# A late ring of eight split halves, a fourth key block in plain fp32, probabilities returned tile by tile, and a last unit in two halves

## The chip, the cores and the metric

The kernel runs on the 8 cores of one Trainium2 chip. Each core computes 64 of the 512 tokens: core c owns every eighth token, in reverse order. All cores read the same weights. The metric is the device time of the slowest core in microseconds.

## The reference

One layer of a decoder (SEQ 512, D_MODEL 2048, 16 heads of 128, D_FF 8192), all in float32:

```
h = RMSNorm(x);  proj = h @ w_in                    # q, k, v of three head groups
out_a = dilated_attention(qa, ka, va)               # 6 heads, three patterns (window, dilation)
out_b = diff_attention(qb, kb, vb)                  # 4 heads, two softmax maps, p0 - lam * p1
out_c = stick_breaking_attention(qc, kc, vc)        # 6 heads, sigmoid breaks
x = x + concat(out_a, out_b, out_c) @ w_out
h = RMSNorm(x);  x = x + relu(h @ w_mlp_in)**2 @ w_mlp_out
return RMSNorm(x)
```

## The kernel before, in words

**Units and slots.** All large operands come in units of 128 x 2048 fp32 (1 MB): `wqb`, `wqac` (query weights), `xb`, `xt` (x transposed), `wk`, `xk` (x by keys), `wv`, `wo`, `up`, `down`. SP issues the 212 units in one fixed order into 12 slots: 8 in the tile `raw` and 4 more inside `work`. Before a unit's DMA, `slot_free` waits until the slot's former unit is used up. For a unit that is split this is the DVE semaphore `s_lo`; SP waits in order, so one wait holds up all later loads.

**Split halves.** A half is 128 x 1024. `split` on ACT makes its rounded fp32r part (L536), `split` on DVE the remainder (L844). TensorE multiplies both parts; in `three` a product of two split operands takes three fp32r matmuls (hi x hi, hi x lo, lo x hi). Weight halves go into a ring of four (`w_parts`), x halves into a ring of two (`x_parts`). A half is overwritten only when its product is done (`MULTIPLIED`). ACT and DVE follow a written program: a split stands at a fixed place between their other operations.

**Score stage.** The kernel does not form keys. It carries the queries through the key weights (`carry(r)`, plain fp32 matmuls on raw `wk` tiles), ACT and DVE scale and split the result (`carried_hi`, `carried_lo`), and `add_scores(r)` multiplies it with x for four key blocks b = 0 to 3. Since the queries are spread over the sequence, block b needs only SEEN[b] = 64, 48, 32, 16 of them. The 48 steps are 16 for group B, 16 for A (r from 16), 16 for C (r from 32); s = r - 16. `carry(r + 2)` stands behind `add_scores(r)`.

**Return of the probabilities.** Softmax rows of tiles 4 to 6 (group A) are made on ACT (`softmax_rows_hi`, s = 24, 25, 27) and DVE (`softmax_rows_lo`, s = 25, 26, 28). TensorE turns them back to keys in `a_back_to_keys` at s = 28 (blocks 0, 3) and s = 29 (blocks 1, 2), for all three tiles at once.

**Weigh stage.** 32 steps: `weigh(n)` multiplies the probabilities of four key blocks with `xk`, `project(n - 2)` multiplies with `wv`. Then comes `wo` (16 units), and the MLP: 16 chunks of 4 `up` and 4 `down` units. Around `wo` stand the residual, the norm and their short chains through all engines.

Of the kernel before, what the change touches and what calls it, by code (L numbers as in the profile page):

```python
# [46 lines left out]
TILES = 7  # L47
# [18 lines left out]
SPLIT_RING = 4  # L66
# [89 lines left out]
def build(nc, wqb, wqac, xb, wk, wv, wo, w_up, w_down, x_t, x_k, x_own, x_own_t, g_attn, g_final, bias_in, smalls, out):  # L156
    ctx = ExitStack()
    with ctx:
# [51 lines left out]
        q_rows = work[:, 0:2048]  # L210
        zc, tc = work[:, 7168:8128], work[:, 8128:9088]
# [24 lines left out]
        lam_v = given[:, 49:305].rearrange("p (n c) -> p n c", n=4)  # L236
        small = sb("small", [P, 128])
# [78 lines left out]
        s_sc = sem("block_scores_added")  # L316
        s_kss = sem("key_sums_in_psum")
# [37 lines left out]
        s_relu, s_rsq, s_hh, s_hid = sem("relu_made"), sem("relu_squared"), sem("hidden_hi"), sem("hidden_lo")  # L355
        s_gfin = sem("g_final_loaded")
# [19 lines left out]
        def parts_of(half):  # L376
# [6 lines left out]
            return w_parts[:, w % SPLIT_RING, :, :], W_ORDER[w - SPLIT_RING] if w >= SPLIT_RING else None  # L383
# [71 lines left out]
        def _(sp):  # L455
# [16 lines left out]
            for u, (kind, i) in enumerate(UNITS):  # L472
# [5 lines left out]
                if u == EXTRA_FIRST[2]:  # L478
                    sp.wait_ge(s_pl[2], 4)
# [40 lines left out]
        def _(act):  # L520
            done = [0]

            def split(count):

                for _ in range(count):
# [3 lines left out]
                    if u == 0:  # L529
                        act.wait_ge(s_first[h], 16)  # L530
                    else:
# [75 lines left out]
            def b_probs_hi(b):  # L607
                act.wait_ge(s_backb, 2 * (b // 2) + 2)
                for i in range(PASSES):
                    nc.scalar.activation(probs(p_hi, i, b, (6, 0)[i], 2), b_back(b)[:, 2 * i:2 * i + 2, :], ACT.Copy,  # L610
                                         scale=key_rstd[:, b:b + 1]).then_inc(s_ph[1], 1)

            def a_probs_hi(b):
                act.wait_ge(s_backa, 1 if b in (0, 3) else 2)
                nc.scalar.activation(probs(p_hi, 0, b, 0, 6), a_back(b), ACT.Copy, scale=key_rstd[:, b:b + 1])\
# [98 lines left out]
            for n in range(WEIGHS):  # L714
# [29 lines left out]
                if n == 12:  # L744
                    act.wait_ge(s_pe, 1)
                    nc.scalar.preload_act_table(ACT.Sqrt)
                    for b in range(NB):
                        nc.scalar.activation(probs(p_hi, 1, b, 2, 6), c_cols(tc, b), ACT.Copy,
# [8 lines left out]
            split(4)  # L757
# [842 lines left out]
```

## Time and profile before

| | |
|---|---|
| Median of 3 runs | 755.21 us (754.18 to 779.26) |
| Profiled execution | 755.13 us, span of its slowest core (3) 753.4 us |
| Spans of cores 0 to 7 | 740.5, 750.3, 743.4, 753.4, 752.8, 745.8, 749.0, 741.2 us |
| PE / DVE / ACT busy on core 3 | 650.1 / 583.1 / 515.8 us |
| DMA on core 3 | 227.70 MB, queue 1 busy 88.0% of 16 engines' span |
| Chain that ended last | DMA 41%, PE 40%, DVE 11%, ACT 5% |

Times are from the first instruction of the core. Busy PE counts the modelled length of each matmul, and matmuls overlap, so for the cost of a matmul the distance from one start to the next is the number to read. A releaser is what ended an engine's wait.

### The profile page before, as it was taken

What the parts mean: (1) busy time and instruction counts of PE and PEld (TensorE: products, weight loads), DVE (VectorE), ACT (ScalarE), POOL (GpSimd) and SP (SyncE); (2) the same over time, 40 slices, a digit from 0 to 9 for tenths busy, and PEclk for the clock granted to TensorE, in tenths of its full rate; (3) what the DMA queues carried; (4) which work ended last, traced back from release to release, by engine and by line L of the source; (5) the groups of instructions that cost most, each with busy time, mean ns of one, the idle gap of its engine ahead of it and who ended that gap; (6) DMA issues with size and microseconds to landing.
All of it is one profiled execution on the core that took longest, in us unless ns stands there. A gap on an engine that the chain in (4) does not pass through costs nothing.

```text
span 753.4 us, 9055 instructions; the slowest of 8 cores (740.5 to 753.4 us)
## 1 busy us (share of the span) xinstructions
PE 650.1 (86%) x3362; PEld 502.7 (67%) x3362; DVE 583.1 (77%) x645; ACT 515.8 (68%) x640; POOL 4.9 (1%) x13
## 2 busy tenths in 40 slices
PE   4899999999999999979679999887787787777775
PEld 2688899999999989856456666554444444544542
DVE  3597845758449798879798999977787877778786
ACT  4687724646367868768588999776666677767674
POOL 0000010000000000000000000000000000000000
PEclk9999999999789999999889999999999999999999
DMA  8999999875945687679989999999999999999992
GB/s 255 341 334 344 316 277 339 284 263 185 317 184 202 248 277 279 243 279 326 363 272 328 346 339 346 318 341 339 344 340 323 344 345 344 334 335 344 338 363 50
DMA packets 32683, 227.70 MB, mean 302 GB/s; under 512 B 3728, under 2 KB 3856, under 8 KB 5440
## 3 DMA queue, kind: packets, MB, share of 16 engines
q1 hardware_dynamic: 31648, 225.10, 88.0%
q10 hardware_dynamic: 992, 2.03, 1.2%
q8 instruction: 27, 0.44, 0.3%
q14 instruction: 16, 0.13, 0.1%
HBM read 226.53 MB, written 0.58 MB: 301 GB/s over the span
## 4 chain that ended last, share of the span: by engine, by line
DMA 41%; PE 40%; DVE 11%; ACT 5%; issue 2%; SPq 1%; ACTq 0%; DVEq 0%
PE bank L1163 40%; DMA work<-w_down 13%; DMA raw<-w_down 13%; DMA raw<-w_up 9%; DVE w_parts L844 7%; DMA raw<-x_t 3%; ACT w_parts L536 3%; DMA raw<-wqb 2%; DVE x_parts L844 1%; ACT x_parts L536 1%; DVE work L1107 0%; PE bank L1263 0%; SPq L489 0%; DVE carried_ring L1028 0%; DVE work L865 0%
## 5 line engine op out<-in xcount | busy, mean ns | idle before, releaser
L844 DVE TENSOR_TENSOR w_parts<-raw,w_parts 128x1024 fp32r<-128x1024 f32 x250 | 296.4, 1221 | 60.2 <-ACT w_parts L536 59.6
L536 ACT ACTIVATE w_parts<-raw 128x1024 fp32r<-128x1024 f32 x250 | 253.7, 1053 | 78.2 <-DMA raw<-w_down 29.2
L1163 PE MATMUL bank<-w_parts,own_stationary 128*128 128x512 f32 x768 | 224.1, 428 | 44.3 <-DVE w_parts L844 44.0
L1163 PEld LDWEIGHTS bank<-w_parts,own_stationary 128*128 128x128 f32 x768 | 137.3, 196 | 123.6 <-DVE w_parts L844 95.6
L1163 PE MATMUL bank<-w_parts,hidden 128*128 128x512 f32 x512 | 146.3, 419 | 31.5 <-DVE w_parts L844 28.1
L1163 PEld LDWEIGHTS bank<-w_parts,hidden 128*128 128x128 f32 x512 | 88.5, 190 | 83.7 <-DVE w_parts L844 68.9
L844 DVE TENSOR_TENSOR w_parts<-work,w_parts 128x1024 fp32r<-128x1024 f32 x102 | 120.6, 1220 | 21.0 <-ACT w_parts L536 20.7
L536 ACT ACTIVATE w_parts<-work 128x1024 fp32r<-128x1024 f32 x102 | 103.9, 1053 | 31.7 <-DMA work<-w_down 13.9
L1163 PE MATMUL bank<-carried_ring,x_parts 128*128 128x384 f32 (+6 forms) x576 | 93.3, 313 | 1.3 <-DVE carried_ring L850 1.3
L1163 PEld LDWEIGHTS bank<-carried_ring,x_parts 128*128 128x128 f32 x576 | 88.2, 198 | 5.2 <-DVE carried_ring L850 1.9
L543 ACT ACTIVATE carried_ring<-bank,small 128x384 fp32r<-128x384 f32 (+1 forms) x48 | 29.5, 614 | 59.1 <-PE bank L1163 59.0
L1163 PE MATMUL bank<-probs_hi,x_parts 128*128 128x512 f32 (+3 forms) x256 | 62.4, 317 | 2.2 <-issue 1.1
L850 DVE SCALAR_TENSOR_TENSOR carried_ring<-bank,small,carried_ring 128x384 fp32r<-128x384 f32 (+1 forms) x48 | 31.6, 659 | 40.2 <-ACT carried_ring L543 39.9
L844 DVE TENSOR_TENSOR x_parts<-raw,x_parts 128x1024 fp32r<-128x1024 f32 x30 | 36.7, 1222 | 16.4 <-ACT x_parts L536 16.1
L1163 PEld LDWEIGHTS bank<-probs_hi,x_parts 128*128 128x128 f32 x256 | 45.5, 189 | 5.4 <-issue 1.3
L1163 PE MATMUL bank<-q_of_a_and_c,raw 128*128 128x64 f32 x352 | 47.0, 286 | 0.0
L1163 PEld LDWEIGHTS bank<-q_of_a_and_c,raw 128*128 128x128 f32 x352 | 44.2, 202 | 0.0
L1163 PE MATMUL bank<-probs_lo,x_parts 128*128 128x512 f32 (+3 forms) x128 | 41.3, 323 | 0.0
L536 ACT ACTIVATE x_parts<-raw 128x1024 fp32r<-128x1024 f32 x30 | 31.6, 1054 | 9.4 <-DMA raw<-x_t 6.7
L1163 PE MATMUL bank<-w_parts,carried_ring 128*128 128x256 f32 x256 | 36.8, 287 | 0.7 <-DVE work L1001 0.7
L723 ACT ACTIVATE carried_ring<-bank,small 128x512 fp32r<-128x512 f32 x32 | 22.0, 689 | 16.7 <-PE bank L1163 16.7
L1163 PEld LDWEIGHTS bank<-w_parts,carried_ring 128*128 128x128 f32 x256 | 32.3, 189 | 0.8 <-issue 0.8
(157 smaller groups left out, 402.6 us busy)
## 6 DMA issues: line engine op xcount, KB each, us to landing
raw<-w_up SPq DMA_DIRECT2D x43, 1024.0 KB, 33.0
raw<-w_down SPq DMA_DIRECT2D x42, 1024.0 KB, 32.4
work<-w_down SPq DMA_DIRECT2D x22, 1024.0 KB, 32.4
work<-w_up SPq DMA_DIRECT2D x21, 1024.0 KB, 33.3
raw<-wv SPq DMA_DIRECT2D x13, 1024.0 KB, 6.3
raw<-wqac SPq DMA_DIRECT2D x12, 1024.0 KB, 21.7
raw<-wk SPq DMA_DIRECT2D x11, 1024.0 KB, 22.7
raw<-wo SPq DMA_DIRECT2D x11, 1024.0 KB, 7.0
```

The costliest lines, as they stand in the source:

```text
L536: nc.scalar.activation(parts[:, 0, :], raw_half(half), ACT.Copy).then_inc(s_hi, 1)
L543: nc.scalar.activation(carried[:, r % CARRIED_RING, 0, 0:width(r)], bank[4 + r % 2][:, 0:width(r)], ACT.Copy, scale=ga[:, r % NK:r % NK + ...
L723: nc.scalar.activation(weighted[:, n % Y_RING, :, 0, :], by_query(bank[Y_BANK[n % Y_RING]][:, :]), ACT.Copy, scale=ga[:, n % NK:n % NK + 1 ...
L844: nc.vector.tensor_tensor(parts[:, 1, :], src, parts[:, 0, :].bitcast(F32), ALU.subtract)\
L850: nc.vector.scalar_tensor_tensor(lo, bank[4 + r % 2][:, 0:width(r)], ga[:, r % NK:r % NK + 1], hi.bitcast(F32), ALU.mult, ALU.subtract).th ...
L1163: return nc.tensor.matmul(o, a, b, start=start, stop=True, skip_group_check=True)
```

## The change

Five edits:

1. **Late ring.** From the fifth `wo` half on, a weight half goes to one of eight places: the four of `w_parts`, the two of `x_parts`, and the first 2048 columns of `probs_hi` and `probs_lo`. The programs of ACT and DVE split 8 halves instead of 4 behind the second set of output halves, and skip four splits in the first half of the MLP's fourth pass (`LEAD_GIVEN_UP`), so that the lead is back at 4.
2. **Fourth key block in fp32.** For groups A and C in `add_scores`, and in `weigh`, block 3 is one plain fp32 matmul of raw x with an unsplit operand. ACT writes this operand with one more activation per step in the scores (`carried_last`), and into `probs_last` in place of `probs_hi` in the weigh stage. Four DVE remainders for block 3 go. Raw `xt` and `xk` units are now read by TensorE, so SP also waits for `s_sc` or `s_y` before it reuses their slots.
3. **A probabilities** return in three steps, tile by tile, at s = 27, 28, 29.
4. **Last unit** (`down`, 63) is loaded by two DMAs of 512 KB with a semaphore each.
5. `final_sum(1)` stands one half earlier in TensorE's last pass.

```diff
+            late = w - W_NUM["wo", 0, 0]
+            if late < SPLIT_RING:
+                return w_parts[:, w % SPLIT_RING, :, :], W_ORDER[w - SPLIT_RING] if w >= SPLIT_RING else None
+            place = (w_parts[:, 0, :, :], w_parts[:, 1, :, :], w_parts[:, 2, :, :], w_parts[:, 3, :, :],
+                     x_parts[:, 0, :, :], x_parts[:, 1, :, :], *probs_parts)[late % LATE_RING]
+            return place, W_ORDER[w - LATE_RING] if late >= LATE_RING else ("xk", NK // 2 - 1, 1)
...
+                    if kind == "xt" and i >= 4:
+                        sp.wait_ge(s_sc, 4 * i + 4)
+                    if kind == "xk":
+                        sp.wait_ge(s_y, 4 * i + 4)
...
+                if u == len(UNITS) - 1:
+                    for part in range(2):
+                        cols = slice(1024 * part, 1024 * part + 1024)
+                        sp.dma_start(raw_of(u)[:, cols], w_down[i][:, cols]).then_inc(s_last[part], 16)
+                    continue
...
+                if r >= NK:
+                    nc.scalar.activation(carried_last[:, r % CARRIED_RING, :, :],
+                                         bank[4 + r % 2][:, 0:width(r)].rearrange("p (m q) -> p m q", q=NQ)[:, :, 0:SEEN[3]],
+                                         ACT.Copy, scale=ga[:, r % NK:r % NK + 1]).then_inc(s_c3, 1)
...
             out_halves(1)
-            split(4)
+            split(8)
             mixed_hi(1)
             split(4)
...
-                    if (n > 0 or h >= 4) and done[0] < len(ORDER):
+                    if (n > 0 or h >= 4) and not (n == LEAD_GIVEN_UP and h < 4) and done[0] < len(ORDER):
...
+                    if b == 3 and r >= NK:
+                        pe.wait_ge(s_c3, r - NK + 1)
+                        last = mm(score_psum(g, b), raw_half(("xt", r // 4, r // 2 % 2))[:, keys],
+                                  carried_last[:, r % CARRIED_RING, :, :], False)
+                        continue
...
-                if s == 28:
-                    pe.wait_ge(s_el, TILES)
-                    a_back_to_keys((0, 3))
-                if s == 29:
-                    pe.wait_ge(s_pl[1], 8)
-                    a_back_to_keys((1, 2))
+                if s in (27, 28, 29):
+                    if s == 27:
+                        pe.wait_ge(s_pl[1], 6)
+                        pe.wait_ge(s_ph[1], 8)
+                    a_back_to_keys(s - 27)
...
+                    if b == 3:
+                        last = mm(o[:, :, 0:SEEN[b]], raw_half(("xk", 4 * i + fb // 4, fb // 2 % 2))[:, block_cols],
+                                  probs_last[:, i, :, :], False)
+                        continue
...
-                    if n == len(MLP) - 1 and h in (4, 6):
-                        final_sum((h - 4) // 2)
+                    if n == len(MLP) - 1 and h in (4, 5):
+                        final_sum(h - 4)
```

The first place is TensorE's row around s = 28, before the change (`own_stationary` and `hidden` hold the two parts of the softmax rows, `ident_r` the identity, `carried_ring,x_parts` are the scores, `q_of_a_and_c,raw` is a carry):

```order
L1163 MATMUL bank<-carried_ring,x_parts 128x96 x3
L1163 MATMUL bank<-q_of_a_and_c,raw 128x64 x6
L1163 MATMUL bank<-ident_r,own_stationary 128x128
L1163 MATMUL bank<-ident_r,hidden 128x128
L1163 MATMUL bank<-ident_r,own_stationary 128x128
L1163 MATMUL bank<-ident_r,hidden 128x128
L1163 MATMUL bank<-ident_r,own_stationary 128x128
L1163 MATMUL bank<-ident_r,softplus_and_softmax_lo 128x128
```

The same engine at s = 29 in the changed kernel, with the end of the step ahead of it:

```order
L1197 MATMUL bank<-carried_ring,x_parts 128x192 x3
L1197 MATMUL bank<-work 128x96
L1197 MATMUL bank<-q_of_a_and_c,raw 128x64 x6
L1197 MATMUL bank<-ident_r,own_stationary 128x128
L1197 MATMUL bank<-ident_r,softplus_and_softmax_lo 128x128
L1197 MATMUL bank<-ident_r,own_stationary 128x96
L1197 MATMUL bank<-ident_r,softplus_and_softmax_lo 128x96
L1197 MATMUL bank<-ident_r,own_stationary 128x64
L1197 MATMUL bank<-ident_r,softplus_and_softmax_lo 128x64
```

Before, the tile whose remainder lies in `softplus_and_softmax_lo` (the last one made) is read at s = 28; now it is read at s = 29, one step later. The three matmuls of block 3 have become one matmul on `work` (the place of `carried_last`), and its stationary operand is raw x.

The second place is DVE behind the weigh stage (L1001 adds the output halves, L1009 makes a remainder of the mixed heads, L1014 and L1018 are a head norm), before:

```order
L1001 TENSOR_TENSOR work<-bank,work 128x256 x4
L844 TENSOR_TENSOR w_parts<-raw,w_parts 128x1024 x4
L1009 TENSOR_TENSOR own_stationary<-bank,own_stationary 128x6x64
L844 TENSOR_TENSOR w_parts<-raw,w_parts 128x1024 x4
L1014 RECIPROCAL work<-work 128x128
```

and now:

```order
L1035 TENSOR_TENSOR work<-bank,work 128x256 x4
L878 TENSOR_TENSOR w_parts<-raw,w_parts 128x1024 x2
L878 TENSOR_TENSOR x_parts<-raw,x_parts 128x1024 x2
L878 TENSOR_TENSOR probs_hi<-raw,probs_hi 128x1024
L878 TENSOR_TENSOR probs_lo<-raw,probs_lo 128x1024
L878 TENSOR_TENSOR w_parts<-raw,w_parts 128x1024 x2
L1043 TENSOR_TENSOR own_stationary<-bank,own_stationary 128x6x64
```

Eight splits instead of four stand ahead of the mixed heads' remainder.

## Rows read from the trace of the kernel before

**Rows 1.** Cores: span and mean granted clock.
```profile
core 3: 753.4 us, clock 0.970
core 6: 749.0 us, clock 0.976
```
**Rows 2.** Chain that ended last: start us, us, what.
```profile
704.34 34.84 DMA work<-w_down
```
**Rows 3.** Windows of core 3: PE, PEld, DVE, ACT, POOL busy, PEclk, DMA share, GB/s.
```profile
195.00:216.00 21.00, 20.39 (x101) 20.21 (x100) 6.70 (x11) 5.22 (x10) 0.00 (x0) 0.59 0.79 259
216.00:316.00 100.00, 96.63 (x678) 91.71 (x677) 83.78 (x101) 76.58 (x100) 0.00 (x0) 1.00 0.69 251
313.00:390.00 77.00, 62.70 (x272) 45.01 (x271) 67.34 (x72) 56.92 (x72) 0.00 (x0) 0.93 0.86 297
390.00:740.00 350.00, 286.27 (x1080) 180.58 (x1078) 290.00 (x273) 258.24 (x285) 0.00 (x0) 0.99 0.99 335
```
**Rows 4.** Timeline of core 3, TensorE from step s = 27 to the weigh stage.
```profile
192.12 1.77 PE L1163 MATMUL bank<-carried_ring,x_parts 128*128 128x384 f32 x12
...
195.85 0.33 PE L1163 MATMUL bank<-ident_r,own_stationary 128*128 128x128 f32 x1 [0.61 <-DVE softplus_and_softmax_lo L898]
...
215.62 0.46 PE L1163 MATMUL bank<-probs_hi,x_parts 128*128 128x512 f32 x1
```
**Rows 5.** The same two step starts on core 6, and its window.
```profile
191.49 1.77 PE L1163 MATMUL bank<-carried_ring,x_parts 128*128 128x384 f32 x12
...
207.65 0.48 PE L1163 MATMUL bank<-probs_hi,x_parts 128*128 128x512 f32 x1 [0.50 <-issue]
...
195.00:216.00 21.00, 19.21 (x142) 18.52 (x143) 10.36 (x15) 11.85 (x21) 0.00 (x0) 1.00 0.96 309
```
**Rows 6.** Timeline of TensorE, a score step's end and a carry of group B.
```profile
150.21 0.77 PE L1163 MATMUL bank<-carried_ring,x_parts 128*128 128x192 f32 x6
150.81 0.40 PE L1163 MATMUL bank<-q_of_a_and_c,raw 128*128 128x64 f32 x2
...
62.22 1.10 PE L1163 MATMUL bank<-q_of_b,raw 128*128 128x128 f32 x8
63.08 2.09 PE L1163 MATMUL bank<-w_parts,own_stationary 128*128 128x512 f32 x8
```
**Rows 7.** Timeline of TensorE, end of one weigh step.
```profile
304.40 0.28 PE L1163 MATMUL bank<-probs_lo,x_parts 128*128 128x128 f32 x1
304.51 0.27 PE L1163 MATMUL bank<-probs_hi,x_parts 128*128 128x128 f32 x1
```
**Rows 8.** The chain between two stretches of TensorE in the weigh stage.
```profile
258.40 1.14 ACT probs_hi L748 x3
...
273.61 1.43 PE bank L1163 x9
```
**Rows 9.** Timeline, score step r = 41: its carry through ACT, DVE, TensorE.
```profile
183.55 0.58 ACT L543 ACTIVATE carried_ring<-bank,small 128x384 fp32r<-128x384 f32 x1 [0.79 <-PE bank L1163]
185.09 0.61 DVE L850 SCALAR_TENSOR_TENSOR carried_ring<-bank,small,carried_ring 128x384 fp32r<-128x384 f32 x1
186.26 1.04 PE L1163 MATMUL bank<-carried_ring,x_parts 128*128 128x384 f32 x5
```
**Rows 10.** Timeline at the end of the weigh stage: SP's issues, TensorE, DVE.
```profile
304.89 0.33 SPq L489 DMA_DIRECT2D work<-wo  x1
306.03 0.33 SPq L489 DMA_DIRECT2D raw<-wo  x1
...
313.18 3.08 PE L1163 MATMUL bank<-w_parts,carried_ring 128*128 128x256 f32 x24
...
325.15 0.56 DVE L1009 TENSOR_TENSOR own_stationary<-bank,own_stationary 128x384 fp32r<-128x384 f32 x1 [2.03 <-ACT work L702]
```
**Rows 11.** Timeline of the tail, DVE and TensorE.
```profile
740.29 2.36 DVE L844 TENSOR_TENSOR w_parts<-work,w_parts 128x1024 fp32r<-128x1024 f32 x2 [0.46 <-ACT w_parts L536]
...
743.70 1.20 PE L1163 MATMUL bank<-w_parts,hidden 128*128 128x512 f32 x4
```

More of the change, by code:

```diff
@@ L65 @@
 RAW_RING, EXTRA = 8, 4
-SPLIT_RING = 4
+SPLIT_RING, LATE_RING = 4, 8
+LEAD_GIVEN_UP = 3
 Y_RING = 3
@@ L210, in build @@
         q_rows = work[:, 0:2048]
+        carried_last = work[:, 7168:7456].rearrange("p (s m q) -> p s m q", s=CARRIED_RING, m=MAPS)
         zc, tc = work[:, 7168:8128], work[:, 8128:9088]
@@ L236, in build @@
         lam_v = given[:, 49:305].rearrange("p (n c) -> p n c", n=4)
+        probs_last = given[:, 49:305].rearrange("p (i h q) -> p i h q", i=PASSES, h=PASS_HEADS)
         small = sb("small", [P, 128])
@@ L609, in b_probs_hi @@
                 for i in range(PASSES):
-                    nc.scalar.activation(probs(p_hi, i, b, (6, 0)[i], 2), b_back(b)[:, 2 * i:2 * i + 2, :], ACT.Copy,
-                                         scale=key_rstd[:, b:b + 1]).then_inc(s_ph[1], 1)
+                    first = (6, 0)[i]
+                    nc.scalar.activation(probs(p_hi, i, b, first, 2) if b < 3 else probs_last[:, i, first:first + 2, :],
+                                         b_back(b)[:, 2 * i:2 * i + 2, :],
+                                         ACT.Copy, scale=key_rstd[:, b:b + 1]).then_inc(s_ph[1], 1)
             def a_probs_hi(b):
-                act.wait_ge(s_backa, 1 if b in (0, 3) else 2)
-                nc.scalar.activation(probs(p_hi, 0, b, 0, 6), a_back(b), ACT.Copy, scale=key_rstd[:, b:b + 1])\
+                act.wait_ge(s_backa, 3)
+                nc.scalar.activation(probs(p_hi, 0, b, 0, 6) if b < 3 else probs_last[:, 0, 0:6, :], a_back(b), ACT.Copy, scale=key_rstd[:, b:b + 1])\
                     .then_inc(s_ph[0], 1)
@@ L747, in _ @@
                     for b in range(NB):
-                        nc.scalar.activation(probs(p_hi, 1, b, 2, 6), c_cols(tc, b), ACT.Copy,
+                        nc.scalar.activation(probs(p_hi, 1, b, 2, 6) if b < 3 else probs_last[:, 1, 2:8, :],
+                                             c_cols(tc, b), ACT.Copy,
                                              scale=key_rstd[:, b:b + 1]).then_inc(s_ph[2], 1)
@@ L975, in _ @@
                 if s in (20, 23):
-                    for b in ((0, 1) if s == 20 else (2, 3)):
+                    for b in ((0, 1) if s == 20 else (2,)):
                         b_probs_lo(b)
@@ L990, in _ @@
                 if s in (30, 31):
-                    for b in ((0, 3) if s == 30 else (1, 2)):
+                    for b in ((0,) if s == 30 else (1, 2)):
                         a_probs_lo(b)
@@ L1056, in _ @@
                 if n == 13:
-                    for b in range(NB):
+                    for b in range(3):
                         dve.wait_ge(s_ph[2], b + 1)
@@ L1068, in _ @@
             add_out_halves(1)
-            split(4)
+            split(8)
             mixed_lo(1)
@@ L1128, in _ @@
                 for h in range(8):
-                    if (n > 0 or h >= 4) and done[0] < len(ORDER):
+                    if (n > 0 or h >= 4) and not (n == LEAD_GIVEN_UP and h < 4) and done[0] < len(ORDER):
                         split(1)
@@ L1297, in c_sums, with a_back_to_keys @@
                 last.then_inc(s_tri, 1)
-            def a_back_to_keys(blocks):
-                for b in blocks:
-                    for t in range(3):
-                        for i, part in enumerate(softmax_rows(TILES_B + t, b)):
-                            last = mm(a_back(b)[:, 2 * t:2 * t + 2, :], part,
-                                      ident_r[:, :].rearrange("p (h q) -> p h q", h=2)[:, :, 0:SEEN[b]], i == 0)
+            def a_back_to_keys(t):
+                pe.wait_ge(s_el, TILES_B + t + 1)
+                for b in range(NB):
+                    for i, part in enumerate(softmax_rows(TILES_B + t, b)):
+                        last = mm(a_back(b)[:, 2 * t:2 * t + 2, :], part,
+                                  ident_r[:, :].rearrange("p (h q) -> p h q", h=2)[:, :, 0:SEEN[b]], i == 0)
                 last.then_inc(s_backa, 1)
```

18 lines of the change are left out of this document (13 added, 5 removed).

## The prediction
> **What bounds the kernel now.** I read the cores first, then the chain of waits, then the windows by stage, then the timeline at the places that the change touches. Core 3 ends last at 753.4 us, core 6 took 749.0 us [rows 1]. The profiled execution took 755.13 us, so 1.7 us lie outside the span, and it agrees with the median of 755.21 us; the sum below is made against 755.1 us.
>
> The end of the chain is a load that took 34.84 us from issue to landing [rows 2]: it stood in a queue of about eleven loads, since one megabyte at 335 GB/s takes 1.049 / 0.335 = 3.1 us. From 390 to 740 us the DMA share is 0.99 and the rate 335 GB/s [rows 3]. There no engine's speed matters. A unit must land before it can be used, and all bytes still to move at 390 us set the end. The engines set the end only before that, through idle DMA: the share is 0.69 from 216 to 316 us and 0.86 from 313 to 390 us [rows 3]. In those stretches the slots are full, a load waits for a slot, and slots come free as fast as TensorE (96.6 of 100 us busy from 216 to 316 us) and DVE (67.3 of 77 us from 313 to 390 us) use up units. So a microsecond saved on TensorE before 313 us brings all later loads forward by one, up to the point where DMA is saturated. That is the frame for every term: what does it do to the time at which DMA becomes saturated, and to the bytes left then?
>
> **The A probabilities (edit 3).** At s = 28 TensorE is idle for 0.61 us behind DVE's remainder of the last tile [rows 4]; I count 0.8 us with the gap that two matmuls keep anyway. In the changed order that tile is read one step later, behind twelve more score matmuls, a carry and eight returns, so it is ready well ahead. No work is added: 24 matmuls before, 24 now. I take 0.8 us, between 0.6 and 0.8 us. The larger part is the clock. On core 3 the granted clock averages 0.59 from 195 to 216 us, on core 6 it stays at 1.00, and both do the same work [rows 3, 5]: 1.2 GHz for most of the window on one, 2.4 GHz on the other. From the start of step 27 to the first weigh matmul core 3 needs 215.62 - 192.12 = 23.5 us, core 6 needs 207.65 - 191.49 = 16.2 us [rows 4, 5]. The fall costs 7.3 us, and ahead of it stands the idle time on TensorE. If the idle time goes, I expect the fall to go: 7.3 us on core 3, nothing on core 6. Bounds: 0 (it comes for another reason) and 7.3.
>
> The Trainium skill (TensorE: Matmul & The Clock Gate, Terms) puts the penalty at the throttled time times one minus the granted ratio. By it the 0.41 that is missing in 21 us would be 8.6 us, 1.3 us more than the two cores' difference; the measured difference decides, since small matmuls here are not slowed in full proportion.
>
> **The fourth key block (edit 2).** In a score step the last six small fp32r matmuls take 150.81 - 150.21 = 0.60 us, 0.10 each [rows 6], so block 3 costs 0.30 us. Its replacement is one plain fp32 matmul of 96 columns. The trace has no such form with 96 columns, but a carry of group B is plain fp32 with 128 columns: four of them, eight records, take 63.08 - 62.22 = 0.86 us, 0.215 us for one matmul [rows 6]. Saved: 0.085 us a step, 32 steps, 2.7 us. In a weigh step block 3 has 128 columns and 0.11 us from start to start [rows 7], three of them 0.33 us; saved 0.33 - 0.215 = 0.115 us. But between 258.40 and 273.61 us the chain runs on ACT and DVE and not on TensorE [rows 8]; there, about five of the 32 steps, a faster TensorE gains nothing: 27 x 0.115 = 3.1, and since the first of three starts closer to its forerunner I take 2.7 us. Bounds for both together: 2 us if each saving is 0.06, 6.5 us if all is kept.
>
> ACT's added activation per score step: it can be no dearer than the 384-column form next to it, 0.58 us, and it stands ahead of it in the chain carry, ACT, DVE, TensorE [rows 9]. It costs nothing where the remainder is ready early enough. The tightest step that I found in group C has DVE done at 185.70 and TensorE starting at 186.26: 0.56 us of cover [rows 9]. I take 0; if the cover goes, one such step costs some tenths. DVE loses four remainders, also covered.
>
> **The slots that are held longer.** SP now waits until the last raw `xt` or `xk` unit is multiplied, not only split. In the score and weigh stages units wait in the slots well ahead of use, so this costs nothing, but at the end it moves bytes. The loads of `wo` 9 and 10 were issued at 304.89 and 306.03 us, one of them into the slot of the last `xk` unit [rows 10]. Now both wait for the last weigh step, which ends at 313.18 us. Two units that had landed by 313 us are then still to move: 2 x 3.1 = 6.3 us of debt.
>
> **The late ring (edit 1).** Against that: from 313 to 390 us DMA is idle for 0.14 x 77 = 10.8 us [rows 3]. DVE frees the slots there, and it stands idle for 2.03 us behind ACT's copy of the mixed heads, because the ring of four left it nothing to split [rows 10]. Four more halves ahead of that point fill this, and the next slots come free 2 to 5 us earlier. With three loads queued at 313 us and a unit freed about every 2.4 us (two remainders, 2.36 us [rows 11]) against 3.1 us to move one, DMA should be saturated from 313 us on. I leave 1 us of idle time: 10.8 - 6.3 - 1 = 3.5 us. Bounds: 0 and 10.8 us. The four splits given up in the fourth pass lie where loads are saturated and cost nothing.
>
> **The tail (edits 4 and 5).** After the last unit DVE makes both remainders in 2.36 us from 740.29, and TensorE starts the second half's product at 743.70 us, behind a sum [rows 11]. With the first half landed some 1.5 us earlier, the second half's remainder is ready about 1.15 us sooner, at 741.5, and the sum stands ahead of it. Saved at most 743.7 - 741.6 = 2.1 us, at least one remainder, 1.1 us; I take 1.8 us. The Trainium skill (DMA: Bandwidth & Descriptors, Anatomy of one DMA) gives each DMA a fixed cost of about 2.0 us beside its bytes. If that were paid once more by the second half, this term would be nil. The queue of eleven loads runs at a share of 0.99 [rows 3], so here I take fixed costs to overlap.
>
> **Sum.** Core 3: 0.8 + 7.3 + 2.7 + 2.7 + 3.5 + 1.8 = 18.8, to 734.6 us. Core 6, without the clock's part: 11.5, to 737.5 us. The slowest core is then one like core 6, and with 1.7 us outside the span the time is 739.2; I say 739 us, 2.1% less. A program of eight cores ends with the unluckiest of them, so the gain of the whole is 16 us, not 19.
>
> **Rivals.**
>
> *The hold eats the ring.* SP waits in order, so each of the last `xk` units can stop loads into free slots, and the debt at 313 us may be three or four units and not two. At 3.1 us each the ring's term is gone and a little more. For it: DMA idles at a share of 0.69 already before 316 us [rows 3], so slots are what loads wait for. Against it: the late saturation leaves 10.8 us to pay it from. Time: 739 + 4 to 6 = 744 us.
>
> *The clock falls all the same.* Score steps are short matmuls, and the fall may follow another short gap of the step or come one stage later. Then one core in eight keeps the 7.3 us: 753.4 - 11.5 + 1.7 = 744, or if a core like 6 has it, 749.0 - 11.5 + 7.3 + 1.7 = 746.5 us. For it: core 6 went through the same order of work without a fall [rows 5], so the gap may not be the whole cause.
>
> *Slower: the added activation stops TensorE.* Place: `add_scores` of a step in which ACT already has a split and a softmax row. Price: with 0.58 us added against 0.56 us of cover [rows 9], TensorE waits; from 0.56 us on every such step pays. Ten such steps at 0.3 us are 3 us, harmless; but each gap of that length may bring a clock fall of 7.3 us, as at s = 28. It decides if four or more falls come on one core: 739 + 4 x 7.3 + 3 = 771 us. Against it: most steps have far more cover than this one, and 96 columns should cost much less than 384.
>
> *The ring does nothing.* The fifth half goes to a place that is only free when the weigh stage is over, and ACT and DVE keep their written order, so DVE may just be busy at the same rate. It was idle for little of that stretch. Then 739 + 3.5 = 742.5 us, from 737.5 + 3.5 + 1.7.
>
> **Chances.** The forecast as it stands 0.50 (734 to 740 us); hold or idle ring 0.25 (742 to 746); clock falls elsewhere 0.15 (744 to 748); slower 0.07; something that helps more, 0.03. A difference of 2% is about what a measurement can tell from no change: below 740.1 us is faster, above 770.3 us slower. Faster 0.50, within 2% 0.45, slower 0.05. The range from 732 to 750 us leaves out the slow rival and a little on the other side: the low end is the forecast with the ring's full 10.8 us on every core, the high end the second rival with no tail gain and half of the fp32 gain. The likeliest case's own range is 734 to 742 us.
>
> **What would show it.** The gap at s = 28 gone and the granted clock at 1.00 on all cores from 190 to 210 us; score steps of 2.85 us and weigh steps of 2.75 us; the end of core 3's weigh stage, 313.18 + 3.08 = 316.3 us now [rows 10], about 13.5 us earlier; DMA share above 0.97 from then on; issue of `wo` 9 right behind the last weigh step; the last product about 2 us after the last landing. The prediction is wrong if plain fp32 at 96 or 128 columns takes over 0.3 us, if the clock falls in the score stage, or if DMA idles behind 310 us.

## The result and the profile after

The changed kernel took 747.19 us (median of 9, 744.63 to 766.49), the kernel before in the same session 756.75 us (752.12 to 792.45). The ratio is 0.9889, 95% interval 0.9855 to 0.9924: about 8.4 us (1.1%) faster, where the forecast was 739 us and 16 us faster. Measured again beside the first experiments the ratio was 0.9855 (0.9822 to 0.9887), 10.9 us. The two intervals overlap. Some executions, 766.49 and 792.45 us among them, are in a slower state of the chip, and all ratios and means below leave them out.

The cores of the changed kernel, span and mean granted clock:

```profile
core 0: 740.9 us, clock 0.944
...
core 3: 735.1 us, clock 0.977
core 4: 745.1 us, clock 0.939
...
core 6: 736.7 us, clock 0.981
```

Core 3 was forecast at 734.6 us and core 6 at 737.5 us; both came out within a microsecond. That was luck: cores 0 and 2, which had no clock fall near 195 us before either, stayed where they were (740.5 to 740.9 and 743.4 to 743.2 us), though the sum forecasts 11.5 us for any such core. The slowest is now core 4. Which core is slowest changes from run to run: core 6 of the changed kernel ended between 731.3 and 741.9 us in six runs. So besides the slowest core I use the **mean of the eight cores** below. It was 747.0 us in the profile before and 739.5 us after.

TensorE of core 3 at the third step of the return, which answers to [rows 4]; columns are start us, us, engine, line, operation, tiles, count, and in brackets the idle time before and its releaser:

```profile
194.30 1.48 PE L1197 MATMUL bank<-q_of_a_and_c,raw 128*128 128x64 f32 x12
195.59 0.31 PE L1197 MATMUL bank<-ident_r,own_stationary 128*128 128x128 f32 x1
195.73 0.27 PE L1197 MATMUL bank<-ident_r,softplus_and_softmax_lo 128*128 128x128 f32 x1
```

No row has a bracket: the idle time is gone. The next row is the same core's window, with [rows 3] for comparison:

```profile
190.00:210.00 20.00, 18.16 (x134) 17.28 (x133) 10.72 (x14) 12.05 (x23) 0.00 (x0) 1.00 0.91 286
```

The granted clock is 1.00, where it was 0.59. No core of the changed kernel falls there. Now the stages by windows of core 3 (columns as in [rows 3]: busy PE, PEld, DVE, ACT, POOL, then PEclk, DMA share, GB/s):

```profile
195.00:305.00 110.00, 103.92 (x714) 97.69 (x713) 90.18 (x112) 83.65 (x115) 0.00 (x0) 1.00 0.76 255
305.00:390.00 85.00, 68.63 (x276) 51.59 (x277) 77.31 (x79) 63.40 (x81) 0.00 (x0) 0.88 1.00 339
400.00:700.00 300.00, 246.79 (x934) 155.89 (x932) 247.05 (x232) 220.19 (x245) 0.00 (x0) 0.99 1.00 339
```

From 305 us on DMA is saturated, as forecast (in the trace of before this window reads 0.86 and 299 GB/s on core 3). But the window ahead of it moves less than the five cores that reached the weigh stage first did before: 255 against 264 to 269 GB/s. The table shows where the microseconds are, as means over the eight cores of the profiled runs:

| | before | after | gain |
|---|---|---|---|
| start of the first `wo` product, us | 310.5 | 302.8 | 7.7 |
| last landing, us | 733.3 | 726.6 | 6.7 |
| from there to the end, us | 13.7 | 12.9 | 0.8 |

"Last landing" is, here and below, the end of the last 8 KB packet on the core. It belongs to the small load of the final norm's weights, which SP issues right behind the last unit; the semaphore of the last unit itself comes 0.6 to 0.8 us earlier (732.5 and 726.0 us in the two profiles).

The engines arrive at `wo` 7.7 us earlier, and the ring adds nothing to that by the end.

### The profile page after: what moved, and what is told of

The parts are those of the page before. It is cut to its first block, busy times and chain, and to the rows that moved or that the text cites. A ratio compares the mean times of both kernels' runs of the same rounds, so it can differ in the third digit from the quotient of the medians.

```text
span 745.1 us, 8976 instructions; the slowest of 8 cores (735.1 to 745.1 us)
## 1 busy us (share of the span) xinstructions
PE 644.0 (86%) x3298; PEld 507.7 (68%) x3298; DVE 581.9 (78%) x641; ACT 519.9 (70%) x672; POOL 4.9 (1%) x13
## 4 chain that ended last, share of the span: by engine, by line
DMA 48%; PE 28%; DVE 17%; ACT 4%; issue 2%; SPq 1%; ACTq 0%; DVEq 0%
PE bank L1197 28%; DMA raw<-w_down 18%; DMA raw<-w_up 9%; DMA work<-w_down 9%; DVE w_parts L878 7%; DMA raw<-wqac 6%; DVE x_parts L878 4%; DMA raw<-x_t 4%; DMA raw<-wqb 2%; DVE probs_hi L878 2%; DVE probs_lo L878 2%; ACT w_parts L562 1%; ACT x_parts L562 1%; DVE work L1141 0%; ACT probs_hi L562 0%
## 5 line engine op out<-in xcount | busy, mean ns | idle before, releaser
L878 DVE TENSOR_TENSOR w_parts<-raw,w_parts 128x1024 fp32r<-128x1024 f32 x154 | 184.0, 1220 | 38.0 <-ACT w_parts L562 37.9
L562 ACT ACTIVATE w_parts<-raw 128x1024 fp32r<-128x1024 f32 x154 | 156.0, 1052 | 45.3 <-DMA raw<-w_down 15.9
L1197 PE MATMUL bank<-w_parts,own_stationary 128*128 128x512 f32 x448 | 132.1, 436 | 27.9 <-DVE w_parts L878 27.5
L1197 PEld LDWEIGHTS bank<-w_parts,own_stationary 128*128 128x128 f32 x448 | 85.2, 205 | 68.3 <-DVE w_parts L878 47.8
L878 DVE TENSOR_TENSOR x_parts<-raw,x_parts 128x1024 fp32r<-128x1024 f32 x78 | 93.3, 1221 | 24.6 <-ACT x_parts L562 23.8
L1197 PE MATMUL bank<-w_parts,hidden 128*128 128x512 f32 x256 | 77.1, 444 | 19.6 <-DVE w_parts L878 16.2
L1197 PE MATMUL bank<-carried_ring,x_parts 128*128 128x384 f32 (+4 forms) x480 | 80.6, 314 | 1.5 <-DVE carried_ring L884 1.4
L878 DVE TENSOR_TENSOR w_parts<-work,w_parts 128x1024 fp32r<-128x1024 f32 x54 | 64.4, 1221 | 13.2 <-ACT w_parts L562 13.2
L1197 PE MATMUL bank<-probs_hi,x_parts 128*128 128x512 f32 (+2 forms) x192 | 53.5, 340 | 3.2 <-issue 2.0
L1197 PE MATMUL bank<-x_parts,own_stationary 128*128 128x512 f32 x160 | 49.5, 452 | 0.8 <-DVE x_parts L878 0.6
```

The costliest lines, as they stand in the source:

```text
L562: nc.scalar.activation(parts[:, 0, :], raw_half(half), ACT.Copy).then_inc(s_hi, 1)
L878: nc.vector.tensor_tensor(parts[:, 1, :], src, parts[:, 0, :].bitcast(F32), ALU.subtract)\
L1197: return nc.tensor.matmul(o, a, b, start=start, stop=True, skip_group_check=True)
```

## The experiments

"Mean" is the mean of the eight cores, and "slowest" the slowest core, both averaged over a kernel's runs; the standard error is 0.2 to 0.7 us for means and 0.2 to 1.1 us for the slowest. Each of the three groups ran on a chip of its own, with the kernel before beside it: mean 745.9, 747.1, 746.9 and slowest 751.8, 752.3, 752.6 us. So a difference of two kernels from different groups carries up to 1.2 us that may be the chip's. Where this matters I also give the difference of their gains over the kernel before, each on its own chip.

### First group: the change with one part undone

**The change once more.**

> The changed kernel once more, as the measure for the three beside it. Expected 747 us (745 to 749), mean of the eight core spans 739.5 (738 to 741), and the two marks that the explanation rests on: last large transfer landed at 726.6 us on the mean of the cores, DMA share 1.00 from about 305 us on.

741.99 us, ratio 0.9855. Mean 736.8, slowest 740.8, last landing 724.2 us: somewhat better than expected on all three, on a chip whose saturated rate was 341 and not 339 GB/s. This is the reference for the comparisons below.

**Ring of four.**

> The change without the ring of eight: the late weights again have four places and the lead as before; fp32 block, holds, return by tiles and halved last unit stay. Theory A (the transfers set the end, and the ring gives back what the holds took): without the ring the queue idles again between 305 and 390 us as in the kernel before, about 7 us of its time at full share, so the last landing is 6 to 8 us later than 726.6 and the time 753 to 755. Theory B (the ring moves transfers earlier, but at a saturated rate that gives nothing): last landing within 1.5 us of 726.6 and the time 746 to 749. The prediction's own term (3.5 us net of a 6.3 us debt) asks for 10 us, 757.

```diff
-            if late < SPLIT_RING:
+            if True:
-            split(8)
+            split(4)
-LEAD_GIVEN_UP = 3
+LEAD_GIVEN_UP = -1
```

744.45 us, ratio 0.9864 (0.9830 to 0.9898). Mean 737.9, slowest 741.3, last landing 726.4 us. The ring is worth 1.1 us of the mean. Theory A, with 6 to 8 us, and the prediction's 10 us fall; theory B is nearest, though the landing is 2.1 us later than in the repeat and the time below its range, as that of the repeat is.

**Without the fp32 block and without its holds.**

> The change without its fp32 block: block 3 is again three products with its remainders made, and the two holds on the transfers of the score and weigh stages, which only the fp32 product needs, are gone; ring of eight, return by tiles and halved last unit stay. Theory A (the holds delay units that the ring cannot make up, since from 305 us on the queue is full): the queue moves more before 305 us (265 GB/s instead of 253 between 195 and 305), the last landing is 3 to 6 us earlier than 726.6 and the time 741 to 744, although the weigh stage ends about 4 us later on PE. Theory C (the products saved matter more than the hold): last landing 1 to 3 us later, 748 to 751.

```diff
-                    if kind == "xt" and i >= 4:
-                        sp.wait_ge(s_sc, 4 * i + 4)
-                    if kind == "xk":
-                        sp.wait_ge(s_y, 4 * i + 4)
...
-                    if b == 3 and r >= NK:
...
-                    if b == 3:
```

743.58 us, ratio 0.9867 (0.9842 to 0.9892). Mean 738.1, slowest 741.8. The rate between 195 and 305 us rose to 267 GB/s as theory A said. The time lies in its range only because the repeat of the change was itself at 742; against that, this kernel is 1.3 us slower in the mean and lands at 724.9 instead of 724.2 us. Theory A falls in this form, theory C is nearest.

**The old return.**

> The change with the return of the A probabilities put back as it was before, in two parts behind the last softmax remainder at the 28th and 29th score step; all the rest stays. The idle before step 28 and the fall of the granted clock behind it come back on some cores (about 195 to 212 us). Theory D (the return carries most of the gain): slowest core 6 to 9 us later, 753 to 756, the mean of the core spans 3 to 5 later. Theory A: the cores with the fall lose 7 us of PE time in a stage where the transfers wait for PE, and the ring cannot give this back as the queue is full behind it: the slowest core +4 to +8, cores without a fall within 1.5 us of the changed kernel. Rival E (the ring's slack absorbs it): within 2 us of 747 on every core.

```diff
-                if s in (27, 28, 29):
...
-                    a_back_to_keys(s - 27)
+                if s == 28:
+                    pe.wait_ge(s_el, TILES)
+                    a_back_to_keys((0, 3))
+                if s == 29:
...
+                    a_back_to_keys((1, 2))
```

748.05 us, ratio 0.9919 (0.9893 to 0.9946). Slowest 745.4, so 4.6 us more than the change; mean 740.2, 3.4 more. Rival E falls and theory A's range holds; D's range is missed on the slowest core and met on the mean. The idle time is back; here on core 3, then on core 2, and it is 0.94 or 0.95 us on all eight:

```profile
192.42 0.33 PE L1197 MATMUL bank<-ident_r,own_stationary 128*128 128x128 f32 x1 [0.95 <-DVE softplus_and_softmax_lo L932]
```
```profile
191.79 0.33 PE L1197 MATMUL bank<-ident_r,own_stationary 128*128 128x128 f32 x1 [0.94 <-DVE softplus_and_softmax_lo L932]
```

and the windows behind it, core 3 and then core 2:

```profile
190.00:212.00 22.00, 21.05 (x107) 20.92 (x106) 7.71 (x11) 6.21 (x14) 0.00 (x0) 0.61 0.80 268
```
```profile
190.00:212.00 22.00, 19.23 (x140) 18.20 (x140) 11.36 (x14) 12.82 (x23) 0.00 (x0) 1.00 0.86 287
```

Both cores have the same idle time, and only one has the fall to 1.2 GHz. It fell on three of the eight cores (3, 4, 5). With the idle time it can fall; without it, it fell there on none of the 96 cores of the twelve other profiles. Cores 3 and 4 reached the weigh stage at 211.7 and 212.1 us, the five cores without a fall at 204.9 us on average: 7.0 us for 17.1 us at half clock. The Trainium skill (TensorE: Matmul & The Clock Gate, Terms) would make that, as an estimate, 17.1 x 0.5 = 8.5 us; as in the kernel before, the measured loss is smaller.

What the first group left: without the ring the gain is nearly whole, without the fp32 block too. Either the two do the same thing, or neither does anything.

### Second group: both undone, the holds alone, one load, places by release

**Neither ring nor fp32 block** (both edits above undone).

> The change with neither the ring of eight nor the fp32 block (so no holds): return by tiles and halved last unit alone. With both it was 0.9855 of the kernel before, without the ring 0.9864, without the fp32 block 0.9867. Theory S (the two are substitutes: each alone fills the idle transfer time between 305 and 390 us, and behind 390 us the queue is full anyway): without both, the share there falls back to 0.88, the last landing is 3 to 5 us later than without one of them, ratio 0.990 to 0.992 (about 748). Theory N (neither matters, the gain beyond the return comes from the end of the program): ratio 0.985 to 0.988, as with either of them.

747.3 us, ratio 0.9904 (0.9866 to 0.9942). Mean 742.0, slowest 745.0, last landing 729.3 us. Theory S holds. The four kernels make a square, in means:

| | no fp32 block, no holds | fp32 block and holds |
|---|---|---|
| ring of four | 742.0 | 737.9 |
| ring of eight | 738.1 | 736.8 |

Either edit alone gives 4 us; the second gives 1.1 to 1.3 more. The corner with neither is from another chip than the three others. By gains over the kernel before (5.1, 8.0, 7.7 and 9.0 us in the order of the rows) either edit alone gives 2.6 to 2.9 us. Here are the windows of core 3 that show it, the kernel with neither and then the one without the fp32 block:

```profile
195.00:305.00 110.00, 106.09 (x752) 101.08 (x751) 88.85 (x109) 80.66 (x109) 0.00 (x0) 1.00 0.84 269
305.00:390.00 85.00, 67.48 (x275) 49.36 (x275) 72.30 (x78) 61.00 (x78) 0.00 (x0) 0.90 0.91 298
```
```profile
305.00:390.00 85.00, 67.64 (x282) 50.59 (x281) 77.10 (x82) 63.80 (x83) 0.00 (x0) 0.90 0.97 323
```

**The holds alone.** The two `wait_ge` lines are put into the kernel with neither, where nothing needs them.

> The kernel 'neither' with the two holds on the transfers of the score and weigh stages put in, although nothing needs them there: the price of the holds by themselves. Theory A (a debt of two units, forecast 6.3 us): 1 to 2 MB fewer by 305 us; the idle of 305 to 390 us takes it back when there is no ring, so of 4 us (253 instead of 265 GB/s over 110 us) no more than 1 is left, within 1.5 us of 'neither'. If the debt stays until the end, 4 to 6 us slower than 'neither'.

748.07 us, ratio 0.9917 (0.9886 to 0.9947). Mean 742.5, 0.5 us more than without. Core 3:

```profile
195.00:305.00 110.00, 106.11 (x752) 101.08 (x752) 88.78 (x109) 80.69 (x108) 0.00 (x0) 1.00 0.78 248
305.00:390.00 85.00, 68.21 (x271) 50.49 (x270) 72.06 (x77) 60.14 (x77) 0.00 (x0) 0.88 0.97 323
```

The first row is 21 GB/s poorer than with neither, the second 25 GB/s richer, and the work on TensorE is the same. Nearly all of it is lost in the first 35 us. Here are the windows from 195 to 230 and from 230 to 305 us with neither, and then with the holds:

```profile
195.00:230.00 35.00, 33.42 (x243) 32.11 (x242) 24.44 (x32) 25.65 (x36) 0.00 (x0) 1.00 0.81 272
230.00:305.00 75.00, 72.67 (x511) 68.97 (x510) 64.41 (x79) 55.01 (x74) 0.00 (x0) 1.00 0.85 267
```
```profile
195.00:230.00 35.00, 33.42 (x242) 32.16 (x242) 24.38 (x32) 25.65 (x36) 0.00 (x0) 1.00 0.66 213
230.00:305.00 75.00, 72.69 (x511) 68.92 (x511) 64.40 (x79) 55.04 (x73) 0.00 (x0) 1.00 0.83 265
```

In the mean of the cores the kernel with the holds is 2.2 MB behind at 230 us and 2.5 MB at 305 us. SP's issues show the mechanism (start us, us from the first to the last of the row, and their count), with neither and then with the holds:

```profile
211.20 8.35 SPq L507 DMA_DIRECT2D raw<-wv  x2
220.36 0.33 SPq L507 DMA_DIRECT2D raw<-x_k  x1
227.18 4.99 SPq L507 DMA_DIRECT2D raw<-wv  x2
```
```profile
216.35 11.74 SPq L511 DMA_DIRECT2D raw<-wv  x2
228.15 0.42 SPq L511 DMA_DIRECT2D raw<-x_k  x1
228.62 0.42 SPq L511 DMA_DIRECT2D raw<-wv  x1
```

With neither, loads go out one or two at a time. With the holds SP issues one load at 216.35 us and the next at 227.77 us, though the first had landed at 222.07 us: for more than 5 us nothing was queued. Then three go out within 0.9 us, the second and third without a wait of their own, so the slots behind the held one had been free. The pattern repeats every 11 to 14 us until the end of the weigh stage. From 230 us on it costs little, 265 against 267 GB/s.

**One load for the last unit.** The halving and its two semaphores are undone; `final_sum(1)` stays early.

> The change with its last w_down unit loaded in one DMA again; the final sums stay where the change puts them. Prediction's term: the halves save 1.8 us at the end, so 1.8 slower than the change. Theory P (the halves go in packets of 4 KB, which move 250 GB/s where packets of 8 KB move 340, so the last landing is 1 us later and takes back most of the gain): within 0.8 us of the change, tail from last landing to the end 1 to 2 us longer and last landing 1 us earlier.

743.95 us, ratio 0.9858 (0.9814 to 0.9902). Mean 736.7 against 736.8: theory P holds in the time, the halves are worth nothing that can be told. (By gains over the kernel before, one load is 1.3 us better, on two chips; in the pair `by_release` and `by_release_h` below the halves are about 1 us better.) In the profiled runs the last landing is at 723.1 instead of 724.2 us. The halved unit moves in 256 packets of 4 KB at a mean 0.265 us (0.25 to 0.27 us by kernel), the whole unit in 128 packets of 8 KB at 0.39 us, over 16 engines. By this estimate it takes 256 x 0.265 / 16 = 4.2 us against 3.1 us. The landing is 1.1 us later, but 0.16 MB of it, 0.5 us, were missing already at 390 us, so about 0.6 us are shown for the packets. Behind the landing 0.7 us come off: 12.0 us from landing to end in the mean of the cores without a clock fall there, against 12.7 us with one load; theory P had asked for 1 to 2 us. The Trainium skill (Perfetto Trace Analysis, DMA Optimizations) says that going from small transfers to 4 or 8 KB improves throughput, and that splitting helps if the DMA engines are generally idle; this queue is full. The packets agree as to the direction: 16 x 4096 B / 0.265 us = 247 GB/s for 4 KB, 340 for 8 KB, both worked out from mean durations.

**Places by release.** The program that deals out the raw slots takes the one whose unit is last used earliest. It did not know of the holds.

> The change, but the raw places are dealt out by when the holds really free them: a unit that fp32 products still read counts as used 4.5 halves longer, so SP waits less in order for a place that is still held. Theory A (the holds cost bytes before 305 us, and everything behind is full): 255 to 265 GB/s between 195 and 305 us instead of 253, last landing 2 to 4 us earlier, ratio 0.981 to 0.983. Rival (the raw places themselves are full of units that are held, whatever their order): 253 GB/s, ratio 0.984 to 0.987 as for the change.

```diff
+HELD = 4.5
+        for ki, u in UNIT.items():
+            LAST_USE[u] += HELD if ki[0] == "xk" or ki[0] == "xt" and ki[1] >= 4 else 0
```

740.28 us, ratio 0.9804 (0.9759 to 0.9849). Mean 732.4, slowest 736.4: 4.4 us better than the change in both (5.6 us by gains over the kernel before, since the change was measured on another chip). Theory A holds, with more bytes than it asked for and a ratio just under its range. Nothing is computed otherwise, only the slots are in another order. Core 3, and then SP's issues in the change and here, in the stretch where the holds cost bytes:

```profile
195.00:305.00 110.00, 103.86 (x714) 97.61 (x713) 90.17 (x112) 83.62 (x115) 0.00 (x0) 1.00 0.83 274
305.00:390.00 85.00, 70.00 (x279) 52.69 (x280) 77.90 (x81) 64.47 (x82) 0.00 (x0) 0.88 1.00 339
```
```profile
213.57 11.34 SPq L513 DMA_DIRECT2D raw<-wv  x2
224.96 0.42 SPq L513 DMA_DIRECT2D raw<-x_k  x1
225.43 0.42 SPq L513 DMA_DIRECT2D raw<-wv  x1
```
```profile
217.38 0.33 SPq L516 DMA_DIRECT2D work<-wv  x1
217.81 0.38 SPq L516 DMA_DIRECT2D raw<-wv  x1
224.21 0.33 SPq L516 DMA_DIRECT2D raw<-x_k  x1
224.64 5.69 SPq L516 DMA_DIRECT2D raw<-wv  x2
```

The bursts of three are gone. From 195 to 230 us core 3 moves 277 GB/s where the change moves 226; from 230 to 305 us it is 272 and 267. Behind 305 us both kernels run at 1.00. The new order was not run in a kernel without the holds, so it is not shown how much of the 4.4 us another order would give by itself.

### Third group: the value of the ring without a debt, and the return alone

**The return alone**, put into the kernel before.

> The kernel before with one part of the change alone: the A probabilities returned tile by tile at the 27th to 29th score step. Theory A: the clock fall behind step 28 goes, so the slowest core is that of a core without it; with the end of the program as before (13.7 us from last landing to end) it is about 2 us over 'neither' (mean of the cores 742.0, slowest 745.0): mean 744, slowest 747, ratio 0.991 to 0.994. Rival (the fall costs only what the idle transfer time does not cover, and cores without the fall then set the end): ratio over 0.995. By the prediction (8.1 us on the slowest core, and the next slowest 2.7 better) 749.

748.89 us, ratio 0.9929 (0.9901 to 0.9957). Mean 743.3, slowest 747.1: 3.6 and 5.5 us better than the kernel before. No core falls near 195 us.

**Places by release, ring of four.**

> The kernel 'by_release_h' without the ring of eight: fp32 block with holds, raw places dealt out by release, late weights in four places. What the ring is worth when the holds owe nothing. With them in the old order the ring was worth 1.1 us of the mean of the cores (737.9 against 736.8). Theory S (idle transfer time is filled either by owed units or by the ring): now nothing is owed, the share from 305 to 390 us falls to 0.90 to 0.95, and the kernel is 3 to 4 us slower than 'by_release_h' (mean 732.4): 735.5 to 736.5, ratio about 0.985. Rival (the ring is worth 1 us whatever is owed): mean 733.5, ratio 0.982.

744.18 us, ratio 0.9851 (0.9814 to 0.9888). Mean 738.4, slowest 741.3. Core 3:

```profile
195.00:305.00 110.00, 103.80 (x713) 97.54 (x712) 90.19 (x112) 83.66 (x116) 0.00 (x0) 1.00 0.83 274
305.00:390.00 85.00, 70.02 (x275) 51.82 (x276) 73.04 (x75) 61.05 (x76) 0.00 (x0) 0.88 0.96 313
```

The ring is worth 738.4 - 732.4 = 6.0 us of the mean here (5.0 against the kernel with one load), and 1.1 in the change. The rival, 1 us in any case, falls; the kernel is 2 us slower than theory S put it. The 6.0 us compare two chips (6.1 by gains over the kernel before), the 5.0 us one chip but a whole and a halved last unit. And with the ring of four the order of the slots gains nothing (737.9 and 738.4), while with the ring of eight it gains 4.4.

**Held longer.** `HELD = 8.5`.

> As 'by_release_h', with the held units counted as used 8.5 halves longer instead of 4.5. If the order of the places is by then right (theory A), nothing is left to gain: mean of the cores within 1 us of 732.4, ratio 0.980. If SP still waits in order for held places, 1 to 2 us faster; if other units are now waited for too long, up to 3 us slower.

738.56 us, ratio 0.9792 (0.9767 to 0.9817), mean 734.2. The mean is 0.8 us above the next kernel and 1.8 us above 'by_release_h', with 56.6 MB moved by 195 us where that one has 57.5: no gain is left in this direction, and the third branch is nearest.

**Places by release, one load.**

> As 'by_release_h', with the last w_down unit in one DMA. On the change this was even (mean 736.7 against 736.8: 1.1 us earlier landing, 1 us longer tail), so within 1 us of 'by_release_h' here too, ratio 0.979 to 0.982; it also stands as a second measure of the places dealt out by release.

738.04 us, ratio 0.9788 (0.9762 to 0.9814), mean 733.4, slowest 736.7. This or its sister with halves beats the kernel before by about 2% and the change by about 0.6%; the two are not told apart.

### The account in bytes

Since the rate behind 390 us is 339 to 342 GB/s in every kernel, the megabytes moved by then are microseconds: 1 MB is 2.9 us. Means over the cores of the profiled runs:

| kernel | MB at 305 us | MB at 390 us | last landing, us |
|---|---|---|---|
| return alone | 87.56 | 113.02 | 729.1 |
| neither | 87.56 | 113.02 | 729.3 |
| holds alone | 85.03 | 112.72 | 731.4 |
| ring only (no fp32 block) | 87.47 | 114.98 | 724.9 |
| fp32 block and holds, ring of four | 86.09 | 114.11 | 726.4 |
| the change | 86.04 | 114.93 | 724.2 |
| by release, ring of four | 87.88 | 114.34 | 725.8 |
| by release, ring of eight | 87.70 | 116.43 | 720.8 |

The holds take 2.5 MB by 305 us, and where the ring has four places all but 0.3 MB is back by 390 us, since DMA has idle time there. With the ring of eight there is none: the change is 1.66 MB behind "by release" at 305 us and still 1.50 MB at 390 us, 4.4 us. **This debt is what keeps the ring from paying.** The queue that should have repaid it was the queue that the ring had filled. (The last landings of the two differ by 3.4 us, the means of the spans by 4.4.)

## Why the prediction missed, step by step

Of the 16 us forecast, 8.4 were measured at first and 10.9 with the second measure. The step that failed is the one on the held slots and the ring, and the fp32 block was priced too high. All the signs that the prediction named came true on core 3 (no idle time and a granted clock of 1.00 at the return, steps of 2.83 and 2.75 us, the weigh stage over 14 us earlier, a share of 1.00 behind it, 0.22 us for the plain fp32 product), and still only half to two thirds of the gain came: none of the signs counts the bytes moved when DMA becomes saturated.

**The bound: right.** DMA saturates at 305 us and all bytes left then set the end. The last column of the table follows the third within about 2 us in all eight rows.

**The return: right in mechanism and size.** 0.8 + 7.3 us on a core with the fall, 0.8 on the others; the slowest core should go from 753.4 us to one like core 6 at 749.0 less 0.8, 5.2 us. Measured alone: 5.5 us. That the numbers agree so well is in part luck: core 6, the model of a core without the fall, had a clock fall of its own in the tail (15.2 us where most cores of that profile have 13.5), so it was no typical core. The mean of the cores, 3.6 us, is the safer figure.

**The fp32 block: mis-sized.** Forecast 5.4 us. A plain fp32 product of 96 columns takes 0.22 us to the next start, one of 128 columns 0.14:

```profile
150.24 0.38 PE L1197 MATMUL bank<-work,raw 128*128 128x96 f32 x2
150.45 1.48 PE L1197 MATMUL bank<-q_of_a_and_c,raw 128*128 128x64 f32 x12
...
290.55 0.39 PE L1197 MATMUL bank<-small_inputs,work 128*128 128x128 f32 x2
290.69 1.20 PE L1197 MATMUL bank<-w_parts,carried_ring 128*128 128x256 f32 x8
```

Score steps went to 2.83 us and weigh steps to 2.75, as expected, and the stage from the first weigh product to the first `wo` product from 100.5 to 98.5 us on core 3 (2.0 us, not 2.7). Yet `wo` starts only 3.6 us earlier (306.0 to 302.4 us, neither against fp32 block with holds), and the score stage contributed 1.6 us of the 2.7. The whole was worth 4.1 us of the mean with the ring of four, or 2.9 us by gains over the kernel before, since the two kernels ran on different chips. ACT's added operation cost nothing that shows, and the rival built on it did not occur.

**Hold and ring: the step that failed.** The sum read 10.8 - 6.3 - 1 = 3.5 us. The debt was right in bytes (two units, 2.1 MB; measured 2.5), but not in its place. The prediction says that in the score and weigh stages the holds cost nothing and that `wo` 9 and 10 at the end make the debt. `wo` 9 did go out right behind the last weigh product (299.27 us on core 3), but 2.2 of the 2.5 MB were already missing at 230 us, behind the first holds of the weigh stage. That the bytes agree is luck.

The idle time was wrong in size. Its 10.8 us are those of the kernel before, and the other edits had already used half: the mean share from 305 to 390 us is 0.90 with neither and 0.94 with the fp32 block placed by release, so 0.06 x 85 = 5 us were left to fill, and the ring without debt measured 6.0. In the change itself the debt had used most of the rest: with the ring of four and the holds the share there is 0.98, which leaves 0.02 x 85 = 1.7 us, and the ring measured 1.1. So the form of the sum, idle time less debt, was right, and its idle time was not. Against the 3.5 us of the sum, the ring gave 1.1 us and the holds alone cost 0.5 us: 0.6 us. (The ring's two values, 6.0 and 1.1 us, differ by the 4.4 us between the two orders of the slots with eight places, and by 0.5 us, within the noise, with four; this is one subtraction in two ways, not a second proof.)

The rival "the hold eats the ring" had this mechanism, in-order waits at free slots, and its 744 us is nearest to what was measured; I gave it too small a chance. Why the fp32 block shortens the idle time behind 305 us as well is not settled by these runs.

**The tail: half right.** The last product starts at 725.51 us on core 3, 1.9 us behind the last landing as forecast and 2.6 us behind that of the unit's second half (722.92 us), and without a clock fall the tail is 12.0 us instead of 13.6. But the landing came later, by about 0.6 us for the 4 KB packets. The second half landed 2.4 us behind the first on core 3, where its 128 packets alone make 2.1 us. So the second half did not pay the 2.0 us once more that the prediction weighed and set aside. (The section of the Trainium skill that it names for them is on DMAs that GpSimd issues, while SP issues these.) What the two edits at the end gave is 743.3 - 742.0 = 1.3 us (1.5 by gains over the kernel before), and one load with the earlier sum is as good. On core 4, the slowest of the first profile, a clock fall in the tail lengthened it:

```profile
728.00:732.00 4.00, 3.42 (x6) 1.25 (x6) 4.00 (x5) 2.11 (x3) 0.00 (x0) 0.60 0.03 13
```
```profile
728.58 1.88 PE L1197 MATMUL bank<-x_parts,hidden 128*128 128x512 f32 x4 [1.61 <-DVE x_parts L878]
730.40 1.97 PE L1197 MATMUL bank<-x_own_rows,halves 128*64 128x512 f32 x2
```

The same rows took 1.19 and 1.07 us on core 3. The granted clock was at the lower level, 1.2 GHz, for most of this window (mean 0.60), behind 1.61 us without work, and the tail 15.6 us.

**In sum**, in means of cores and from one kernel to the next: return 3.6, end of the program 1.3, fp32 block 4.1, ring 1.1: 10.1 us, against 9.0 measured directly (from unrounded means). The difference is the chips': by gains over the kernel before the four are 3.6, 1.5, 2.9 and 1.1 us, which make up the 9.0. For a core without the fall, the last three were forecast at 5.4 + 3.5 + 1.8 = 10.7 us and gave 5.5 to 6.5.

## What to carry to other kernels

Where a queue ends up saturated, count an edit by the bytes moved at the moment it saturates; idle time behind that moment repays late loads only until some other edit fills it, so the terms of two edits that draw on the same idle time must not be added. When an edit makes a buffer come free later, tell the allocator: three lines that dealt out slots by their new release were worth at least as much as the whole fp32 block, though only with the ring of eight; with the ring of four they gained nothing. And where an in-order issuer sends loads in bursts, it has been standing at one held slot while others were free.

## What was not expected of the hardware

- The same 0.94 us of idle TensorE was followed by a fall to 1.2 GHz on three cores and by none on the other five of one execution. The loss was 7.0 us for 17.1 us at half clock.
- Of the 80 cores in the ten profiled kernels with a halved last unit, 10 had such a fall between the last landing and the end, and their tail was 15.1 us in the mean instead of 12.0.
- In the profiled run after, four cores (0, 1, 4, 5) were granted 0.80 of the clock for some 150 us. On core 4, DMA did not notice:

```profile
380.00:530.00 150.00, 134.96 (x497) 99.92 (x497) 126.67 (x122) 111.33 (x125) 0.00 (x0) 0.80 1.00 338
```

- Packets of 4 KB took 0.25 to 0.27 us in the mean and those of 8 KB 0.38 to 0.39 us. By these durations 16 engines move about 247 and 340 GB/s.
